# Expert biases as two half-height matmuls per pair of banks, and four weight pairs split during the out-projection, in a hybrid attention and mixture-of-experts layer

### Which function is being tuned?

```python
mixed = jnp.concatenate([rms_norm(att, g_attn_out[l]), rms_norm(conv, g_conv_out[l])], axis=-1)
h = h + mixed @ w_out[l]                               # out-projection
h = h + moe(rms_norm(h, g_ffn[l]), ...)                # experts
...
def expert_block(args):                                # a block of tokens of one expert e
    xb, e = args
    hid = clamped_swiglu(xb @ w_gu[e] + b_gu[e])       # w_gu[e] 1024 x 2048, b_gu[e] 2048
    return hid @ w_down[e] + b_down[e]                 # w_down[e] 1024 x 1024
```

### Which lines change?

The bias table is 1024 columns wide and uses all 128 partitions: rows 0 to 63 hold the gate half (upper part, lower part), rows 64 to 127 the up half. Each of the four bias matmuls then contracts 64 rows, alternately rows 0 to 63 and 64 to 127, in the bank order 0, 2, 1, 3. The selector's row numbers repeat four times. The first four pairs' upper and lower parts are made between the row tiles of the out-projection instead of after the first gather.

```diff
-        bgu_rows = view(misc, 0, 2 * FF, rows=2 * E)
+        bgu_rows = view(misc, 0, FF)
-        bgu = sb("bgu", [P, 2 * FF], F32R)
+        bgu = sb("bgu", [P, FF], F32R)
+        EARLY_UPPER = ((0,), (1, 2), (3,), ())
+        EARLY_LOWER = ((), (0,), (1,), (2, 3))
...
-                    for r in range(2):
-                        sp_.dma_start(bgu_rows[r * E:(r + 1) * E, :], b_gu[0]).then_inc(bgu_in, 16)
+                    for r in range(4):
+                        sp_.dma_start(bgu_rows[r * E:(r + 1) * E, :], b_gu[0, :, (r // 2) * FF:(r // 2 + 1) * FF]).then_inc(bgu_in, 16)
...
             def gate_and_up_biases():
-                for b in range(4):
-                    pe.matmul(banks[b][0:SLOTS, :], sel[:, :], bgu[:, b * 512:(b + 1) * 512], start=True, stop=False)
+                for b in range(2):
+                    for half in range(2):
+                        rows = slice(half * 2 * E, (half + 1) * 2 * E)
+                        pe.matmul(banks[2 * half + b][0:SLOTS, :], sel[rows, :], bgu[rows, b * 512:(b + 1) * 512], start=True, stop=False)
...
-                    act.activation(bgu[0:2 * E, :], bgu_rows, ACT.Copy).then_inc(bgu_hi, 1)
+                    act.activation(bgu[:, :], bgu_rows, ACT.Copy).then_inc(bgu_hi, 1)
...
                 for c in range(2):
                     act.activation(rowsT[i % 2][:, 4 * c:4 * c + 4, :], banks[4 + c][:, :].rearrange("p (a b) -> p a b", b=P), ACT.Copy).then_inc(rowT_ready, 1)
+                for g in EARLY_UPPER[i]:
+                    upper(None, g)
...
-            for g in range(GU_PAIRS):
+            for g in range(STAGES, GU_PAIRS):
                 upper(None, g)
...
-            v.memset(bgu[2 * E:P, :].bitcast(F32), 0.0)
             v.wait_ge(bgu_hi, 1)
-            v.tensor_tensor(bgu[E:2 * E, :], bgu_rows[E:2 * E, :], bgu[E:2 * E, :].bitcast(F32), ALU.subtract).then_inc(bgu_ready, 1)
+            for r in (1, 3):
+                low_rows = slice(r * E, (r + 1) * E)
+                v.tensor_tensor(bgu[low_rows, :], bgu_rows[low_rows, :], bgu[low_rows, :].bitcast(F32), ALU.subtract).then_inc(bgu_ready, 1)
...
                     v.tensor_tensor(o, banks[(2 * i + n) % 4][:, :], o, ALU.add).then_inc(res_added, 1)
+                    if n == 0:
+                        for g in EARLY_LOWER[i]:
+                            lower(None, g)
...
             for g in range(GU_PAIRS):
-                lower(None, g)
+                if g >= STAGES:
+                    lower(None, g)
                 if g == 1:
...
-            step(g.tensor_scalar(bgu_past, bgu_row[:, :], float(E), -float(E), ALU.is_ge, ALU.mult))
-            g.tensor_tensor(bgu_row[:, :], bgu_row[:, :], bgu_past, ALU.add).then_inc(rows_ready, 1)
+            for turn_no in range(3):
+                step(g.tensor_scalar(bgu_past, bgu_row[:, :], float(E), -float(E), ALU.is_ge, ALU.mult))
+                ins = g.tensor_tensor(bgu_row[:, :], bgu_row[:, :], bgu_past, ALU.add)
+                if turn_no < 2:
+                    step(ins)
+                else:
+                    ins.then_inc(rows_ready, 1)
```

More of the change, by code:

```diff
@@ L685, in _ @@
             turn(xs, xs_turned)
-            pe.wait_ge(bgu_ready, 1)
+            pe.wait_ge(bgu_ready, 2)
             pe.wait_ge(xsT_hi, 1)
@@ L781, in _ @@
                 if t == len(HEAD_UNITS) // 2:
-                    act.wait_ge(bgu_in, 32)
-                    act.activation(bgu[0:2 * E, :], bgu_rows, ACT.Copy).then_inc(bgu_hi, 1)
+                    act.wait_ge(bgu_in, 64)
+                    act.activation(bgu[:, :], bgu_rows, ACT.Copy).then_inc(bgu_hi, 1)
                 for n in range(HEAD_JOBS):
@@ L841, in _, with upper @@
             one_over_root(1)
+            def upper(it, g, skip=0):
+                if g < GU_PAIRS or skip:
+                    m = g - skip
+                    act.wait_ge(gu_in[m], 16 if it is None else it * 16 + 32)
+                    src = gu_pair[m]
+                else:
+                    act.wait_ge(dn_in[g - GU_PAIRS], it * 16 + 16)
+                    src = dn_pair[g - GU_PAIRS]
+                free = free_again(it, g, skip)
+                if free is not None:
+                    act.wait_ge(pair_used, free)
+                act.activation(stage[:, g % STAGES, :, :], src, ACT.Copy).then_inc(hi_done, step_of(it, g))
             for i in range(NT):
@@ L1046, in _ @@
                         read_out(n)
-            v.memset(bgu[2 * E:P, :].bitcast(F32), 0.0)
             v.wait_ge(bgu_hi, 1)
-            v.tensor_tensor(bgu[E:2 * E, :], bgu_rows[E:2 * E, :], bgu[E:2 * E, :].bitcast(F32), ALU.subtract).then_inc(bgu_ready, 1)
-            v.wait_ge(bgu_ready, 1)
+            for r in (1, 3):
+                low_rows = slice(r * E, (r + 1) * E)
+                v.tensor_tensor(bgu[low_rows, :], bgu_rows[low_rows, :], bgu[low_rows, :].bitcast(F32), ALU.subtract).then_inc(bgu_ready, 1)
+            v.wait_ge(bgu_ready, 2)
             v.wait_ge(slots_ready, 1)
@@ L1119, in _, with lower @@
             v.memset(row_tab[:, 0:1], int(SKIP)).then_inc(bufs_clear, 1)
+            def lower(it, g, skip=0):
+                if g < GU_PAIRS or skip:
+                    m = g - skip
+                    v.wait_ge(gu_in[m], 16 if it is None else it * 16 + 32)
+                    src, dst = gu_pair[m], gu_low[m]
+                else:
+                    v.wait_ge(dn_in[g - GU_PAIRS], it * 16 + 16)
+                    src, dst = dn_pair[g - GU_PAIRS], dn_low[g - GU_PAIRS]
+                v.wait_ge(hi_done, through(it, g, skip))
+                v.tensor_tensor(dst, src, stage[:, g % STAGES, :, :].bitcast(F32), ALU.subtract).then_inc(lo_done, step_of(it, g))
             v.wait_ge(late_in, 64)
@@ L1259, in _ @@
             assert at_ <= RING
[L1262 to L1272, removed]
             def lower_turned(dst, upper_done, n, done):
```

### What does the profiler show before the change?

How to read it: one execution, slowest core, us unless ns; L and a number is a source line. 1 busy time by engine, 2 the same in 40 slices (tenths; PEclk the granted TensorE clock), 3 DMA queues, 4 the chain that set the end, 5 groups by cost and what they waited for, 6 DMA issues and landing times.

```text
span 1583.9 us, 20745 instructions
## 1 busy us (share of the span) xinstructions
PE 1491.8 (94%) x6895; PEld 1033.9 (65%) x6895; DVE 1248.6 (79%) x1161; ACT 1000.3 (63%) x806; POOL 229.6 (14%) x232
## 2 busy tenths in 40 slices
PE   6999999995899999999999999999999999999992
PEld 5865654453577777777777777777777777777760
DVE  4343553218799999999999999999999999999977
ACT  4334344214577777777777777777777777777751
POOL 2002222000211111112111111111211111111200
PEclk9999999996899999999999999999999999999995
DMA  6201002516699999999999999999999999999917
GB/s 228 97 10 43 12 1 107 193 68 230 253 365 369 362 368 366 357 365 371 361 372 369 372 359 363 365 356 365 363 364 371 370 361 367 368 358 365 369 56 286
DMA packets 91080, 453.18 MB, mean 286 GB/s; under 512 B 11296, under 2 KB 11328, under 8 KB 57200
## 3 DMA queue, kind: packets, MB, share of 16 engines
q1 hardware_dynamic: 83552, 436.07, 72.8%
q0 software_dynamic: 7504, 16.79, 3.1%
HBM read 444.83 MB, written 17.56 MB: 292 GB/s over the span
## 4 chain that ended last, share of the span: by engine, by line
PE 78%; DVE 3%; ACT 1%; issue 0%; DMA 0%; POOL 0%; DVEq 0%; ACTq 0%; POOLq 0%
PE bank L658 67%; PE bank L621 3%; PE bank L652 3%; PE bank L671 2%; DVE res L1350 1%; DVE low L1272 1%; PE bank L742 1%; PE bank L610 0%; PE bank L525 0%; PE bank L646 0%; DMA misc<-ffn_rows,tok_idx 0%; PE bank L551 0%; DVE ring L1357 0%; ACT parts L877 0%; PE bank L600 0%
## 5 line engine op out<-in xcount | busy, mean ns | idle before, releaser
L658 PE MATMUL bank<-parts 128*96 128x512 f32 x3072 | 992.7, 398 | 8.2 <-DVE low L1272 6.1
L1272 DVE TENSOR_TENSOR low<-ring,parts 128x2048 fp32r<-128x2048 f32 x384 | 870.7, 2288 | 68.4 <-ACT parts L877 66.6
L877 ACT ACTIVATE parts<-ring 128x2048 fp32r<-128x2048 f32 x384 | 737.8, 1924 | 279.1 <-PE bank L658 279.1
L658 PEld LDWEIGHTS bank<-parts 128*96 128x96 f32 x3072 | 498.7, 162 | 219.7 <-DVE low L1272 9.0
L658 PE MATMUL bank<-low,parts 128*96 128x512 f32 x1536 | 608.1, 396 | 0.0
L658 PEld LDWEIGHTS bank<-low,parts 128*96 128x96 f32 x1536 | 249.9, 163 | 102.5 <-issue 0.5
L1447 POOL DMA_INDIRECT misc<-ffn_rows,tok_idx x32 | 80.1, 2504 | 961.4 <-DVE tok_idx L1208 961.4
L514 PE MATMUL bank<-parts 128*128 128x512 f32 (+4 forms) x888 | 152.8, 332 | 5.5 <-DVE parts L979 2.8
L514 PEld LDWEIGHTS bank<-parts 128*128 128x128 f32 (+1 forms) x888 | 130.3, 193 | 30.9 <-DVE parts L979 7.2
L979 DVE TENSOR_TENSOR parts<-ring,parts 128x512 fp32r<-128x512 f32 x40 | 29.5, 737 | 70.8 <-ACT parts L759 70.8
L881 ACT ACTIVATE parts<-bank 128x768 fp32r<-128x768 f32 x65 | 51.7, 795 | 29.5 <-PE bank L652 29.5
(11 more groups left out here) (197 smaller groups left out, 807.6 us busy)
## 6 DMA issues: line engine op xcount, KB each, us to landing
ring<-in_w_gu_dram SPq DMA_DIRECT2D x256, 1024.0 KB, 5.9
ring<-in_w_down_dram SPq DMA_DIRECT2D x128, 1024.0 KB, 5.6
ring<-in_w_in_dram SPq DMA_DIRECT2D x6, 2048.0 KB, 9.3
ring<-choice_rows SPq DMA_DIRECT2D x8, 1024.0 KB, 11.9
ring<-in_w_out_dram SPq DMA_DIRECT2D x1, 4096.0 KB, 12.8
res<-in_x_dram SPq DMA_DIRECT2D x4, 512.0 KB, 5.3
ffn_rows<-ring SPq DMA_DIRECT2D x4, 512.0 KB, 2.8
out_dram<-ring SPq DMA_DIRECT2D x4, 512.0 KB, 2.7
```

What stands on the lines that cost most here:

```text
L658: mm = pe.matmul(out_bank[0:SLOTS, :], lhs[:, x_half, k, :], w[:, q * 512:(q + 1) * 512], start=(start and n == 0), stop=(stop and n == 2))
L877: act.activation(stage[:, g % STAGES, :, :], src, ACT.Copy).then_inc(hi_done, step_of(it, g))
L1272: v.tensor_tensor(dst, src, stage[:, g % STAGES, :, :].bitcast(F32), ALU.subtract).then_inc(lo_done, step_of(it, g))
```

### What were the times without the change?

| | before |
|---|---|
| median of 3 runs | 1587.17 us (1586.11 to 1587.53) |
| profiled execution, its own time | 1586.05 us |
| span of the profile | 1583.9 us |
| granted TensorE clock, mean | 0.974 |
| TensorE matmul busy | 1491.8 us (94%) |
| VectorE busy | 1248.6 us (79%) |
| ScalarE busy | 1000.3 us (63%) |
| chain that ended last: the expert products (L658) | 67% of the span |
| bias matmuls (L671), 128 of 128x512, busy | 36.5 us, 409 ns each |
| splits of pairs, VectorE (L1272) | 384 of 2288 ns |
| splits of pairs, ScalarE (L877) | 384 of 1924 ns |
| weight transfers | 384 of 1 MB, 5.6 to 5.9 us to landing |

### What did the forecast say?

The expert loop, set by TensorE, was taken to bound the kernel. Biases 10.2 us plus first item 4.5 us made 14.7 us, so 1572.5 us, range 1566 to 1582.

### What happened to the run time?

Run time went down by 0.5%.

| | before | after |
|---|---|---|
| median | 1586.66 us (5 runs, 1586.11 to 1587.53) | 1578.77 us (5 runs, 1574.96 to 1579.95) |
| ratio after / before | | 0.995, 95% interval 0.9938 to 0.9961 |
| profiled execution, its own time | 1586.05 us | 1579.89 us |
| span of the profile | 1583.9 us | 1577.7 us |

The change is 7.9 us faster by the medians; the interval makes that 6.2 to 9.8 us. The two profiled executions are 6.2 us apart.

A forecast was written before the change was run, and what follows sets the result against it.

The forecast's parts named there:

- TensorE bounds the loop: Expert loop: waits run from one bias group to the next in 35.85 us, nearly all matmuls; transfers have slack.
- Neighbouring matmuls in the two halves of the rows overlap: Bias matmuls, expert loop: four 64-row matmuls in alternating halves, different banks, ideally take 0.47 us instead of 0.93.
- The change of height costs 0.13 us an item: Bias matmuls, expert loop: 0.13 us added to 0.47 ideal makes 0.60 instead of 0.93, saving 0.33 us an item.
- the term of 10.2 us: Bias saving in the expert loop: 0.33 us an item over 31 items; 14 us with perfect overlap.
- The first item gains 4.5 us: First expert item: four pairs split beforehand start an estimated 1.5 us earlier and waits for splits go; 4.5 us.
- the out-projection has room for the splits: Out-projection: ScalarE and VectorE are idle for most of it, so the early splits delay nothing there.
- The fear that the second gather would eat some of the gain: Second gather, after the early splits: part of the early gain could be lost there; no size given.
- The strongest way to be slower: Bias matmuls: no overlap, each pair costs 0.2 us, 12 us in all against 4.5 won; 1595 us; chance of slower 0.03.

### Why was the prediction right in direction and range, and where one term was mis-sized?

The change made the kernel 7.9 us faster (1586.66 to 1578.77 us, ratio 0.995, interval 0.9938 to 0.9961), and the larger part of it comes from splitting the first four pairs during the out-projection: with that alone the kernel took 1580.97 us where the kernel before took 1585.82, and the way from the last router transposes to the loop's first pair was 58.7 us, where it took 62.2 to 63.2 without. The half-height biases give 0.08 us in each of 31 items, 2.5 us. Forecast were 14.7 us, 1572.5 us, in a range of 1566 to 1582. The measured gain is about half of that; it lies in the range because the range was wide, and not because the sum was right.

1. *TensorE bounds the loop, so what is taken off it there is gained in full.* Right. The period of an item followed the bias group in both directions: 35.85 us before, 35.77 after, 36.24 with half-height biases in one half of the rows, 36.24 with the group issued twice. Transfers and splits never took over.

2. *Neighbouring matmuls in the two halves of the rows overlap.* Right, and more fully than forecast inside the stretch. Four half-height matmuls in the same half and eight in alternating halves both take 1.10 to 1.12 us on the chain, and two further pairs in each item lengthened it by 0.47 us, 0.23 a pair. The Trainium skill says the same in "TensorE: Matmul & The Clock Gate", section "Part 3: Packing small matmuls — row/col tiling": matmuls placed on different tiles of the array run concurrently. These runs agree for two row halves.

3. *The change of height costs 0.13 us an item.* Wrong, and this is the step that failed: it costs 0.39 us. With the biases cut to 64 rows but all in the same half, so that nothing can overlap, the item grew from 35.85 to 36.24 us. In the trace of after it lies in three places: the step into the group is 0.33 us instead of 0.23, the group takes 0.64 us for two pairs of 0.23, and the step behind it is 0.32 instead of 0.23. Together 0.10 + 0.18 + 0.09 = 0.37. The remaining 0.02 is not located. The weight loads lose their lead at the same two places: before, the first bias weights were loaded while a product streamed; after, they and the first product's weights behind the group start only with their own matmul, with 0.39 and 0.40 us of idle time on the weight loads ahead of them. The loss comes once for each stretch and not for each pair: with the group issued twice it was still 0.39 us, since the two further pairs added only their own two steps. So each item gains 0.47 - 0.39 = 0.08 us instead of 0.33, and the term of 10.2 us was 2.5. "TensorEngine Tiling (Array Packing)" in the Trainium skill, section "Tiling Modes", Key Properties, has it as a rule: "Changing tiling mode (not just tile) drains the TensorE". The trace agrees, with 0.39 us for the way in and out.

   The estimate came from the attention scores, where four half-height passes took 0.63 us and 0.43 would have been ideal. That is a loss of 0.20 us, seen from the first of them to the next full-height matmul only; the step into the stretch and the step behind that matmul were not in it, and of the 0.20 only 0.13 were carried over. The rest stood in the same trace of before. Full-height passes ahead of the scores, the last of them alone with the first two score passes, and the second full-height pass behind them with its successor:

```profile
107.70 0.62 PE L514 MATMUL bank<-parts 128*128 128x256 f32 x4
```

```profile
108.04 0.28 PE L514 MATMUL bank<-parts 128*128 128x256 f32 x1
108.25 0.49 PE L540 MATMUL bank<-ring 64*128 64x256 f32 x2
```

```profile
109.11 0.40 PE L514 MATMUL bank<-parts 128*128 128x258 f32 x2
```

   Full-height steps are 0.12 us here (107.70 to 108.04 are three, the granted clock from 108 to 110 us was 1.00), so the way from 108.04 to 109.11 would ideally be 0.12 + 0.43 + 0.12 = 0.67 us. It took 1.07: a loss of 0.40 us, the price that the biases then paid.

4. *The first item gains 4.5 us, and the out-projection has room for the splits.* Right in mechanism, and the size within 1 us. From the transposes of the first tokens, the two profiles give 4.8 us: 2.0 us earlier start (6.63 to 4.67 us) and 2.9 us less inside (28.1 to 25.3 us), where 1.5 and up to 3.2 were forecast. But 1.0 us of it is the clock. In the profile of before the first twelve products ran wholly at half clock and took 5.45 us; in two other kernels without the early splits the clock rose among them, they took 4.43 and 4.32 us, and the way from the router's transposes to the loop's first pair was 62.2 us instead of 63.2. Against these the early splits alone give 3.5 us and the whole change 3.8. The out-projection took 61.15 us in both kernels. The fear that the second gather would eat some of the gain did not come true. Shorter biases help at the first item only together with the early splits: with the early splits alone the products start 5.49 us behind the transposes, with both 4.67; without the early splits the first pair still waits for its own split.

5. *The strongest way to be slower*, no overlap and a price at each change of height, came to 0.4 us an item and so near the measured 0.39, but by luck: it charged 0.2 us to each of two pairs, while the price falls due once for the stretch. The missing overlap was wrong. The kernel with half-height biases in one half of the rows is this case without the early splits: 1596.53 us against 1585.82, 10.7 us slower.

The traced parts are 3.8 to 4.8 us at the first item and 2.5 us in the loop, 6.3 to 7.3 us, inside the interval of the measured gain. The two profiles are 6.2 us apart: 4.8 at the first item, 0.9 in the loop's first item, 2.3 in the 29 items behind it and under 0.1 behind those, less the 1.84 that the one of after lost ahead of the out-projection's end. That loss is the clock's: after was 2.1 us ahead at 232 us, then the same twelve projection passes took 4.91 us instead of 3.06 (granted clock from 234 to 242 us 0.57 in place of 1.00), and from 282 to 288 us it was 0.72 in place of 1.00. The 0.9 us in the loop's first item are in the main the clock's too: its first twelve products took 5.43 us at a clock of 0.50 in the profile of before, 4.75 to 4.97 in the other five. The half-level stretches lie differently from run to run and move all these kernels: the kernel before spread over 1581.61 to 1587.71 us in 20 runs, the early splits alone over 1578.41 to 1584.75 in 10. What decides where the clock falls stays open, and with one profile of each kernel so does how much of the 7.9 us comes from it.

### What carries over to other kernels?

Two half-height matmuls in the two halves of the rows cost the time of one, but entering and leaving such a stretch cost 0.39 us here, so a stretch must hide more than that: two hidden matmuls of 0.23 us barely pay. A longer stretch should pay better, since a further pair costs 0.23 us, as the group issued twice shows; no kernel here replaces more than four full-height matmuls by such a stretch. To price such a stretch from a trace, take the starts from the last matmul ahead of it to the second behind it, not the length of the group. Work that the next stage waits for can be moved into an earlier stage where its engines are idle, as the splits were here; check the wait that follows it there (1.59 us of room was left at the last split). Before a difference of 1 us between two profiles is put down to a change, compare the granted clock in the same stretch.

### What was not expected of the hardware?

- The change of height costs as much with nothing overlapped as with two pairs: the item takes 36.24 us with four singles and 35.77 us with two pairs, a difference of two steps of 0.23 us. It is a price of the stretch alone.
- Half of the price (0.18 of 0.37 us) hides inside the group's own time on the chain, the rest in the steps around it, one of them behind the first full-height matmul, where the row of the chain is named for the products and not for the biases.
- The granted clock between 20 and 30 us was 1.00 in one profile, 0.75 in two others and 0.50 to 0.55 in three more, with TensorE 8.3 to 8.5 us busy of 10 in all of them. At the first item the first twelve products took 5.45 us in the profile of before and 4.32 to 4.43 in two kernels with the same work there. A difference of 1 or 2 us between single executions of this kernel says nothing about a change.
